# Softmax denominators from sums of two key tiles: pair sums on VectorE and GpSimd, ones product on TensorE

## The diff under test

The exponentials of two neighbouring key tiles are added first, as bf16: VectorE adds those of the first pair of heads, GpSimd those of the second. Every second step, TensorE multiplies ones with the two sums, in place of every step with the exponentials themselves. The exponential tiles become a ring of six (four as before, and two in parts of other buffers), an exponential waits until the pair sum that reads its old tile is done, and the sums lie in parts of `cqn` and `attT` and two new tiles. The denominators, the reciprocals and the last products of a quad become separate pieces of VectorE's order, which is now set by step. GpSimd's weight casts are set between its pair sums, and one weight block moves in the order of loads.

```diff
     def scalar_1():
         for i, (k, p) in enumerate(STEPS):
             act.wait_ge(s_qk, i + 1)
-            act.activation(out=pt[i % 4][:], in_=Sps[(i + 1) % 2][:], func=AF.Exp, scale=SM_SCALE).then_inc(s_exp, 1)
+            if i >= 6:
+                act.wait_ge(s_pair[p], (k - 3) // 2 + 1)
+            act.activation(out=pt_at(i), in_=Sps[(i + 1) % 2][:].rearrange("p (j t) -> p j t", j=2), func=AF.Exp,
+                           scale=SM_SCALE).then_inc(s_exp, 1)
...
-            for part in range(3):
+            for part in range(2):
...
+        def denominators(k):
+            quad, pair = divmod(k // 2, 9)
+            for p in range(2):
+                pe.wait_ge(s_pair[p], k // 2 + 1)
+            if pair == 0 and quad:
+                pe.wait_ge(s_dcp, quad)
+            for h in range(4):
+                ins = pe.matmul(den_ps[32 * h:32 * h + 32, :], lhsT=ones_bf[:, 0:32],
+                                rhs=pair_at(k, h // 2)[:, h % 2, :], start=(pair == 0), stop=(pair == 8))
+            ins.then_inc(s_den, 1)
...
             sums(k)
+            if k % 2 == 0 and k:
+                denominators(k - 1)
+        denominators(NK - 1)
...
# GpSimd
+        def pair_sum(k):
+            pool.wait_ge(s_exp, 2 * k + 2)
+            if k > 1:
+                pool.wait_ge(s_den, k // 2)
...
+            pool.tensor_tensor(out=pair_at(k, 1), in0=pt_at(2 * k - 1), in1=pt_at(2 * k + 1),
+                               op=ALU.add).then_inc(s_pair[1], 1)
+        for k in range(NK):
+            if k % 2:
+                pair_sum(k)
+            for w in casts.get(k, ()):
+                w_cast(w)
...
# VectorE
+        def pair_sum(k):
+            dve.wait_ge(s_exp, 2 * k + 1)
+            if k > 1:
+                dve.wait_ge(s_den, k // 2)
+            dve.tensor_tensor(out=pair_at(k, 0), in0=pt_at(2 * (k - 1)), in1=pt_at(2 * k),
+                              op=ALU.add).then_inc(s_pair[0], 1)
...
         for k in range(NK):
             quad, kt = divmod(k, 18)
+            if k % 2:
+                pair_sum(k)
             if k in FILL_END:
                 fill_out(FILL_END[k])
             if kt == 17:
-                sums_out(quad)
+                numerators_out(quad)
+            if kt == 0 and k:
+                denominators_out(quad - 1)
```

More of the change, by code:

```diff
@@ L46 @@
 ROOT_AT = {2 * k + 3: n for n, k in SQ_END.items()}
[L49 to L53, removed]
[4 rows of a table removed]
+BETWEEN = {
+    8: [("square", 2, 0)], 11: [("gate", 0)], 12: [("gate", 1)], 14: [("square", 2, 1)], 15: [("gate", 2)],
+    19: [("recip", 0, 0)], 22: [("recip", 0, 1)], 23: [("norm", 2)], 26: [("mult", 0, 0), ("mult", 0, 1)],
+    27: [("gate", 3)], 31: [("conv", 0, 0)], 32: [("gate", 4)], 39: [("recip", 1, 0)], 40: [("recip", 1, 1)],
+    43: [("mult", 1, 0), ("mult", 1, 1)], 44: [("conv", 0, 1)], 47: [("conv", 0, 2)], 48: [("gate", 5)],
+    51: [("square", 3, 0)], 55: [("conv", 0, 3)], 56: [("square", 3, 1)], 59: [("recip", 2, 0)], 60: [("gate", 6)],
+    64: [("norm", 3)], 65: [("recip", 2, 1)], 68: [("mult", 2, 0), ("mult", 2, 1)], 69: [("gate", 7)],
+    73: [("gate", 8)], 76: [("recip", 3, 0)], 77: [("recip", 3, 1)], 80: [("mult", 3, 0), ("mult", 3, 1)],
+    84: [("conv", 1, 0)], 92: [("recip", 4, 0)], 93: [("recip", 4, 1)], 96: [("mult", 4, 0), ("mult", 4, 1)],
+    97: [("conv", 1, 1)], 100: [("conv", 1, 2)], 104: [("conv", 1, 3)], 109: [("recip", 5, 0)],
+    112: [("recip", 5, 1)], 113: [("mult", 5, 0), ("mult", 5, 1)], 127: [("recip", 6, 0)], 128: [("recip", 6, 1)],
+    130: [("mult", 6, 0), ("mult", 6, 1)], 131: [("conv", 2, 0)], 136: [("conv", 2, 1)], 140: [("conv", 2, 2)],
 }
 STREAM = [("w", 0), ("w", 1), ("u", 0), ("w", 2), ("w", 3), ("u", 1), ("u", 2), ("w", 4), ("w", 5)]
-STREAM += [("g", g) for g in range(8)] + [("b", 0)] + [("w", k) for k in range(6, 16)]
+STREAM += [("g", g) for g in range(5)] + [("w", 6)] + [("g", g) for g in range(5, 8)] + [("b", 0)]
+STREAM += [("w", k) for k in range(7, 16)]
 _res = iter(range(32))
@@ L176, in build_program @@
     s_pv = sem("pv_product")
-    s_acc = sem("sums_copied_by_dve")
+    s_pair = sem("pair_sums_by_dve"), sem("pair_sums_by_pool")
+    s_den = sem("sum_product")
+    s_dcp = sem("sums_copied_by_dve")
+    s_acc = sem("numerators_copied_by_dve")
     s_rec = sem("reciprocals_by_dve")
@@ L800, in build_program, with pt_at, pair_at @@
     ones_f = sb("ones_f", 0, [128, 128], F32)
+    pt_x = [sb("pt_x%d" % i, (193 + 2 * i) * KB, [128, 2, 512], BF16) for i in range(4)]
     Sps, num, den_ps, fill_ps = P[0:2], (bank(4), bank(5)), bank(6), bank(7)
+    def pt_at(i):
+        r = i % 6
+        if r < 4:
+            return pt[r][:].rearrange("p (j t) -> p j t", j=2)
+        if i >= 228:
+            return pt_x[r - 4][:]
+        return cqn[:, :, 0:512] if r == 4 else attT[:, 0:2, 1536:2048]
+    def pair_at(k, p):
+        if k >= 114:
+            return pt_x[2 + p][:]
+        if k < 50:
+            return attT[:, 0:2, 1024:1536] if p else cqn[:, :, 1536:2048]
+        return cqn[:, :, 512:1024] if p else attT[:, 2:4, 1536:2048]
     def fill_used(unit):
@@ L822, in gpsimd_1 @@
         pool.memset(u[:, NTOK + 1:NTOK + 2], 0.0).then_inc(s_u0, 1)
-        for k in range(4, 16):
-            w_cast(k)
+        def pair_sum(k):
+            pool.wait_ge(s_exp, 2 * k + 2)
+            if k > 1:
+                pool.wait_ge(s_den, k // 2)
+            if k == 1:
+                pool.wait_ge(s_t12, 8)
+            if k == 51:
+                pool.wait_ge(*fill_used(("q", 1, 7)))
+            if k == 115:
+                pool.wait_ge(*fill_used(("q", 3, 7)))
+            pool.tensor_tensor(out=pair_at(k, 1), in0=pt_at(2 * k - 1), in1=pt_at(2 * k + 1),
+                               op=ALU.add).then_inc(s_pair[1], 1)
+        casts = {2: (4, 5), 36: (6,), 64: (7,), 72: (8,), 78: (9,), 82: (10,), 90: (11,), 104: (12,), 110: (13,), 122: (14,), 138: (15,)}
+        for k in range(NK):
[3 more added lines that the diff above has]
+                w_cast(w)
     def scalar_1():
@@ L880, in sums @@
                 pe.wait_ge(*fill_used(("v", 3, kt - 14)))
-            for part in range(3):
+            for part in range(2):
                 if kt == 0 and quad:
-                    pe.wait_ge(s_acc, 3 * (quad - 1) + part + 1)
+                    pe.wait_ge(s_acc, 2 * (quad - 1) + part + 1)
                 for h in range(4):
[L885 to L890, removed]
-                ins.then_inc(s_pv, 1)
+                    at = (4 * (quad % 2) + h) * 64 + 32 * part
+                    ins = pe.matmul(num[part][32 * h:32 * h + 32, :], lhsT=vals[:, kt, at:at + 32],
+                                    rhs=pt_at(2 * k + h // 2)[:, h % 2, :], start=(kt == 0), stop=(kt == 17))
+                ins.then_inc(s_pv, 1)
+        def denominators(k):
[8 more added lines that the diff above has]
+            ins.then_inc(s_den, 1)
         def fill(k):
@@ L1020, in conv, with numerators_out, denominators_out, recip @@
                                          op0=ALU.mult, op1=ALU.add).then_inc(s_cv, 1)
[L1022 to L1038, removed]
+        def pair_sum(k):
[4 more added lines that the diff above has]
+                              op=ALU.add).then_inc(s_pair[0], 1)
+        def numerators_out(quad):
+            for part in range(2):
+                dve.wait_ge(s_pv, 2 * (18 * quad + 17) + part + 1)
+                dve.tensor_copy(out=att_f[part][:], in_=num[part]).then_inc(s_acc, 1)
+        def denominators_out(quad):
+            dve.wait_ge(s_den, 9 * quad + 9)
+            dve.tensor_copy(out=den[:], in_=den_ps).then_inc(s_dcp, 1)
+        def recip(quad, half):
+            cols = slice(256 * half, 256 * half + 256)
+            dve.wait_ge(s_dcp, quad + 1)
+            dve.reciprocal(out=den[:, cols], in_=den[:, cols]).then_inc(s_rec, 1)
+        def mult(quad, half):
+            dve.wait_ge(s_rec, 2 * quad + 2)
+            dve.wait_ge(s_acc, 2 * quad + half + 1)
+            dve.tensor_tensor(out=attT[:, 2 * (quad % 2) + half, (quad // 2) * 512:(quad // 2 + 1) * 512],
+                              in0=att_f[half][:], in1=den[:], op=ALU.mult).then_inc(s_att, 1)
         for k in range(NK):
             quad, kt = divmod(k, 18)
+            if k % 2:
+                pair_sum(k)
             if k in FILL_END:
@@ L1044, in vector_1 @@
             if kt == 17:
-                sums_out(quad)
[L1046 to L1060, removed]
+                numerators_out(quad)
+            if kt == 0 and k:
+                denominators_out(quad - 1)
+            for what, *args in BETWEEN.get(k, ()):
+                if what == "square":
+                    square(*args)
+                elif what == "norm":
+                    late_cq(*args)
+                elif what == "conv":
+                    conv(*args)
+                elif what == "gate":
+                    gate_term(*args)
+                elif what == "recip":
```

(12 more changed lines are left out.)

## The program it belongs to

```python
def _mla_attend(qn, qr, kn, kr, v):
    scale = (QK_NOPE + QK_ROPE) ** -0.5
    s = jnp.einsum('bqhd,bkhd->bhqk', qn, kn) + jnp.einsum('bqhd,bkd->bhqk', qr, kr)
    p = jax.nn.softmax(s.astype(jnp.float32) * scale, axis=-1).astype(v.dtype)
    return jnp.einsum('bhqk,bkhd->bqhd', p, v)
...
y_conv = (jax.nn.silu(gc) * bc * _short_conv(cc * xc, conv_w)) @ w_out_conv
y_mla = (jax.nn.silu(gm) * att) @ w_out_mla
merged = jax.nn.sigmoid(g_conv) * y_conv + jax.nn.sigmoid(g_mla) * y_mla
out = layer_norm(alpha * x + gate * (merged @ w_o))
```

## The kernel as it stood

| what | value |
|---|---|
| time, median of 3 runs | 709.09 us (708.07 to 710.1) |
| profiled execution, time | 711.18 us |
| its span, slowest core | 710.1 us |
| spans of the 8 cores | 703.6 to 710.1 us |
| busy TensorE / VectorE / ScalarE / GpSimd over the span | 94% / 49% / 59% / 21% |
| from 140 to 180 us: TensorE / VectorE / ScalarE / GpSimd busy, of 40 us | 40.00 / 21.95 / 38.73 / 1.04 us |
| from 340 to 380 us: the same | 40.00 / 12.50 / 38.27 / 1.04 us |
| granted TensorE clock in these two stretches | 1.00, 1.00 |

### One profiled run, no edit

The page is one execution under the profiler, slowest core; times in us unless marked ns, Lnnn a source line. Parts: engine busy times, 40 slices in busy tenths (PEclk is TensorE's granted clock), DMA queues, the critical chain, the costliest instruction groups (busy, mean ns, idle before and its releaser), DMA issues.

```text
span 710.1 us, 17962 instructions; the slowest of 8 cores (703.6 to 710.1 us)
## 1 busy us (share of the span) xinstructions
PE 665.3 (94%) x7071; PEld 321.6 (45%) x7071; DVE 351.2 (49%) x474; ACT 421.0 (59%) x497; POOL 152.2 (21%) x121
## 2 busy tenths in 40 slices
PE   2649889999999999999999999999999999999994
PEld 0023334555554555555855444444444444444442
DVE  0035724545653343535053656445445665665568
ACT  1037699999989999999999524433221232232125
POOL 1027510000020000000000153518202332233236
PEclk9969999999999999999999999999999999999998
DMA  8999942121141000010001278735501212222123
GB/s 240 334 337 312 264 116 61 32 61 33 33 148 49 21 15 2 32 32 3 32 2 33 67 249 250 261 123 145 183 1 59 90 60 89 66 84 90 59 90 148
DMA packets 21299, 76.43 MB, mean 108 GB/s; under 512 B 2401, under 2 KB 4961, under 8 KB 19042
## 3 DMA queue, kind: packets, MB, share of 16 engines
q1 hardware_dynamic: 21218, 75.28, 33.1%
HBM read 64.52 MB, written 8.39 MB: 103 GB/s over the span
## 4 chain that ended last, share of the span: by engine, by line
PE 88%; DMA 4%; SPq 2%; ACT 2%; issue 2%; DVE 1%; DVEq 0%; ACTq 0%
PE pb L870 18%; PE pb L1324 16%; PE pb L888 13%; PE pb L1082 12%; PE pb L1357 8%; PE pb L1333 8%; PE pb L927 8%; DMA xst<-x_t 4%; PE pb L610 3%; PE pb L923 2%; PE pb L920 1%; SPq L387 1%; SPq L299 1%; PE pb L669 1%; SPq L403 0%
## 5 line engine op out<-in xcount | busy, mean ns | idle before, releaser
L829 ACT ACTIVATE pt<-pb 128x1024 bf16<-128x1024 f32 x288 | 287.3, 1023 | 15.3 <-PE pb L870 6.5
L870 PE MATMUL pb<-qT,kT 128*32 128x512 bf16 x2304 | 181.8, 383 | 2.6 <-ACT pt L829 1.5
L1324 PE MATMUL pb<-hxT,wgt 128*128 128x512 bf16 x512 | 115.6, 379 | 0.0
L870 PEld LDWEIGHTS pb<-qT,kT 128*32 128x32 bf16 x2304 | 66.0, 96 | 64.8 <-issue 37.0
L888 PE MATMUL pb<-pt,vals 128*32 128x512 bf16 x1152 | 91.3, 382 | 0.0
L1082 PE MATMUL pb<-hxT,wbf 128*128 128x512 bf16 x384 | 83.1, 379 | 0.0
L1285 ACT ACTIVATE sgc<-pb 128x512 f32<-128x512 f32 x32 | 19.1, 597 | 104.0 <-PE pb L1324 98.5
L1324 PEld LDWEIGHTS pb<-hxT,wgt 128*128 128x128 bf16 x512 | 50.1, 98 | 60.4
L927 PE MATMUL pb<-hxT,wbf 128*32 128x512 bf16 x1024 | 74.4, 382 | 0.0
L310 POOL CAST wbf<-wst 128x1024 bf16<-128x1024 f32 x12 | 12.8, 1078 | 278.5 <-PE pb L927 164.7
L888 PE MATMUL pb<-pt,ones_bf 128*32 128x512 bf16 x576 | 59.4, 383 | 0.0
(11 more groups left out here) (141 smaller groups left out, 725.4 us busy)
## 6 DMA issues: line engine op xcount, KB each, us to landing
wst<-w_blk SPq DMA_DIRECT2D x40, 512.0 KB, 4.7
wa<-w_ada SPq DMA_DIRECT2D x8, 1024.0 KB, 17.3
xst<-x_t SPq DMA_DIRECT2D x8, 1024.0 KB, 12.4
out<-rr SPq DMA_DIRECT2D x15, 512.0 KB, 2.6
wst<-x SPq DMA_DIRECT2D x12, 512.0 KB, 3.9
wst<-w_ada SPq DMA_DIRECT2D x8, 512.0 KB, 4.2
wst<-w_o SPq DMA_DIRECT2D x8, 512.0 KB, 4.6
kT<-krot SPq DMA_DIRECT2D x8, 256.0 KB, 7.5
```

Source lines behind the costliest of these rows:

```text
L829: act.activation(out=pt[i % 4][:], in_=Sps[(i + 1) % 2][:], func=AF.Exp, scale=SM_SCALE).then_inc(s_exp, 1)
L870: ins = pe.matmul(Sps[(i + 1) % 2][m:m + 32, j * 512:(j + 1) * 512], lhsT=kT[:, h0 + j, kt * 128 + m:kt * 128 + m + 32], rhs=qT[:, qc % 2, ...
L1324: ins = pe.matmul(gbank(m, t), lhsT=wgt[:, 2 * i + t, kc * 128:(kc + 1) * 128], rhs=hxT[:, kc, n * 512:(n + 1) * 512], start=(kc == 0), st ...
```

## On the chip

Change in run time: +2.5%.

The changed kernel takes 727.58 us (median of four runs) against 708.88 us before. The ratio is 1.0254, 95% interval 1.0239 to 1.027: slower by about 18.7 us by the medians.

A forecast was written before the change was run, and what follows sets the result against it. It took TensorE as the attention's limit in part, by a little, with ScalarE right behind. 709 - 6.5 + 1.5 gave about 704 us, plus half a microsecond for delayed fills: 704.5 us, range 699 to 715.

The forecast's parts named there:

- only what ScalarE can follow would come through: Attention: ScalarE's 276 exponentials took 290.8 us, need 282.3 at 1.023 us each; two late norms add some 2; about 6.5 to win.
- TensorE's 15.8: Attention: 72 fewer groups of four ones products, each worth about 0.22 us of TensorE, save 15.8 us of its time.
- the signals: GpSimd's pair sums in the attention: about 0.2 us to be taken off their thin time margin.
- The new work should mostly fit: Attention: VectorE's sum comes once in two steps; GpSimd's additions, 2.53 to 2.67 us, have 3.07 us, a thin margin.
- The bound of 1.38 us: VectorE's pair sum in the attention: forecast to take at most twice 691 ns, once in two steps.
- The rival on the other side: Attention: 3.00 us GpSimd sums overrun the ring by 0.15 us, 72 times: 11 us, near 715; slower by over 0.3%: 0.23.
- its own 3.07 us: Attention: three exponentials of 1.023 us, from the end of GpSimd's second input until ScalarE needs the tile back.
- TensorE's wait for the last GpSimd sum: End of the attention: TensorE waits for GpSimd's last sum before the next stage, put at 1.5 us.

## Review

### Why the prediction was wrong

**The main cause.** The changed kernel is 18.7 us slower because VectorE's instructions with two inputs in SBUF and GpSimd's pair sums shut each other out, a whole instruction at a time. A VectorE sum that takes 0.69 us alone took up to 2.63 us when it started just behind a GpSimd sum of 2.13 us. In 18 of 72 pairs the sum, or an instruction right in front of it, was caught in this way, and ScalarE stood until the sum was done, 22.3 us in all. With both sums on VectorE, and nothing else changed, the kernel took 705.11 us instead of 727.58; with additions on GpSimd put beside them that nobody waits for, it took 752.44 us.

**What the prediction had right.** It said that TensorE and ScalarE were both nearly full and that only what ScalarE can follow would come through: about 6.5 us of TensorE's 15.8. With the sums left out the kernel took 701.72 us against 708.25, 6.5 us less. That the two figures meet so exactly is partly luck: in the profiled executions the attention became 8.3 us shorter without the sums (304.3 to 296.0 us), and the 15.8 us of TensorE were not measured by themselves. It put the signals at about 0.2 us; GpSimd's sums start 0.20 us behind the exponential they wait for.

**The step that failed.** "The new work should mostly fit. VectorE's sum, at most twice 691 ns, comes once in two steps." The bound of 1.38 us was taken from a row in which one input lies in PSUM. Alone the addition is even shorter than that, 0.69 us; beside GpSimd's sum it reached 2.63 us, and the old work in front of it became longer too (the convolution's multiply-add from 753 to 1183 ns). The two engines were costed each by itself, as if their sums could run at the same time. They can't: 0.69 + 2.13 us of sums, and the rest of VectorE's work with two inputs in SBUF, have to find their place one behind the other within two steps, four exponentials or about 4.1 us.

**The rival on the other side.** It named a GpSimd sum that takes 3.00 us beside a busy VectorE and overruns the ring of six exponential tiles by 0.15 us in every pair, for 715 us (with its own 3.07 us and 0.2 us of signals the overrun would be 0.13 us). The direction and the neighbourhood of the two engines were right, the side that pays was not: GpSimd's sum took 2.25 us on average, only two took over 3 us, and one single wait of ScalarE (1.8 us) is put down to it. VectorE's sum, given no price of this kind, took the loss, since it stands in a fixed order: GpSimd's sum starts one exponential (1.02 us) and 0.2 us behind VectorE's input, so a VectorE sum that is 1.1 us late meets it and becomes another 2 us late. A fixed addition to all pairs, as that rival counted it, was also the wrong form: VectorE's sum came in time in 54 pairs, and the other 18 cost ScalarE 0.5 to 2.3 us each.

**The end of the stage.** The prediction put 1.5 us on TensorE's wait for the last GpSimd sum. From the last exponential to the end it took 0.7 us more (316.2 against 315.5 us); this moved the sum little.

The range ended at 715 us and missed the time by 12.6 us, since the only loss it allowed for within the steps was that of GpSimd's own length.

### What to carry to other kernels

Before work goes to GpSimd to spare VectorE, list what VectorE does in the same stretch with two inputs in SBUF: each such instruction can wait for a whole GpSimd instruction (0.69 became 2.62 us here), and all that stands behind it in VectorE's order waits along; what read PSUM and one SBUF tile went on at its old pace (691 against 690 ns). Here 144 additions of 0.70 us on VectorE cost 3.4 us (705.11 against 701.72 without any), and the same work with half of it on a GpSimd that had been busy for 21% of the span cost 25.9 us: an engine's low busy share does not show that there is room on it. Where GpSimd must share the stretch, shorter instructions shorten the wait (7 us came back by halving them). An order of VectorE's work that keeps its two-input instructions out of GpSimd's sums was not tried.

### What the runs showed of the hardware

GpSimd's bf16 addition of 128x1024 took 2.13 us in most pairs, against 2.53 and 2.67 us on average in the groups with fp32 inputs of the kernel before; half of it took 1.15 us. VectorE's took 0.69 us. An instruction with one SBUF input was caught as well: the convolution's first product (fp32, a tile times a scalar of each partition) took 0.48 us in six of the seven places where no GpSimd sum ran, and 1.57 to 2.35 us in the four places where it started within the first 1.2 us of one. On this the Trainium skill, page "SBUF — State Buffer", section "Who interferes with whom", states that a `tensor_scalar` can enter a mode that uses both ports and can then contend; the lengthened product agrees with that, and no run here shows the mode itself. The reciprocals of 256 columns, also with one SBUF input, kept their time, 1718 ns before and 1736 after, though four of them started inside a GpSimd sum.
